# One copy of the high key rows in memory, the second made on the chip by GpSimd

## The chip, the cores and the metric

The kernel runs on the 8 cores of one Trainium2 chip. Each core computes its own two blocks of 128 tokens of the output and needs nothing from the others. The metric is the device time in microseconds of the slowest core; the median of several runs is given. A profiled execution is one run of the program, with a trace of each core.

## The reference, cut to what matters

One decoder layer over 2048 tokens of width 1024: a conditioned RMSNorm, one input projection, a sliding-window attention branch (8 query heads, 2 key heads, 64 wide), a forgetting attention branch ("fox", 8 heads of 64), both gated, merged, projected and added to the residual, and a final RMSNorm. The part that the change touches is the forgetting attention:

```python
logits = jnp.einsum('bqhd,bshd->bhqs', qb, k).astype(jnp.float32) * scale
logits = logits + cqb[..., None] - ck          # ck: running sum of log-forget gates, per head and key
mask = kpos[None, :] <= qpos[:, None]
logits = jnp.where(mask, logits, -jnp.inf)
p = jax.nn.softmax(logits, axis=-1)
out = jnp.einsum('bhqs,bshd->bqhd', p, v)
```

## The kernel before, in words

**Numbers in two parts.** Products are made in a rounded fp32 type. To keep fp32 accuracy each operand is split into a high part (rounded) and a low part (the rest), and a product is high x high + high x low + low x high.

**First stage (0 to about 253 us).** Every core normalizes all 2048 tokens in eight pairs of blocks (`PAIRS`, index n) and projects each pair onto the fox keys (four tiles `ct` of 128 rows, each two heads, `keys`) and onto the fox values (`values`). For each of the 32 key tiles VectorE sums the two halves of the product (`sum_k`, L1494), ScalarE rounds the sum to `k_hi` (`k_hi_of`, L1245), GpSimd subtracts to get `k_lo` (L807), and SP's queue stores both to memory (`store_k`, L653 and L655). `k_hi` and `k_lo` have two buffers each, so ScalarE's and GpSimd's step for tile idx waits for the stores of tile idx − 2 (`k_stored`, 5 transfers of 16 each). ScalarE's queue is in a fixed order: the rounding of values (`v_hi_of`, L1253), the squares of the next but one pair and the roundings of the next pair stand behind these steps. SP's queue holds the loads of token pairs, of weight units and the stores in a fixed order too; in the first pair the load of the third pair stands behind the stores of key tiles 0 and 1.

**How keys lie in memory and in SBUF.** The high rows of a head are stored twice (`k_hi_twice`, 4 transfers of 64 KB per tile), the low rows once (`k_lo_rows`, one of 128 KB). Each head is loaded (`load_k`) as `kA` = [high; high] (128 rows, 1024 KB) and `kB` = [low (64 rows, 512 KB); two rows of forget sums (16 KB); two mask rows]. The query tensors fit to that: `qA` = [high; low], `qB` = [high; ones], so a score is `kA`·`qA` + `kB`·`qB` (L1104, L1105). Both `kA` and `kB` have two buffers.

**Second stage (253 us on).** All engines follow one hand-written list of steps (`second_stage`); each engine executes its part of each step in the order of the list. It has: query and gate tiles; eight window heads (i = 0 to 7) with pieces of the gate tiles between them; eight fox heads (i = 8 to 15). In the turn i of a fox head PE turns the probabilities of head i (`turn_p`) in six groups and multiplies them with the values, and between these makes the six scores of head i + 1 (`score`, c = 0 to 5: c 0 and 1 for the first token block, over 1024 keys, c 2 to 5 for the second, over 2048). VectorE takes maxima and low parts, ScalarE exponentials (`exp`) and high parts, GpSimd the additions of a finished head (`head_out`), the scaling of gate rows (`inverse`), roundings of gated rows (`gate_heads`) and the low part of half a weight unit (`split`). `load_k` of head h needs head h − 2's last score (`s_done`). Loads for fox heads 0 and 1 stand in the window heads i = 1 and 5, value loads in 3 and 6, all later ones in the fox turns: keys of head i − 6 at the very start of turn i, behind the gate tile's store that ends turn 7. SP also issues the weight units, each when the buffer three units back is free.

**Queries.** `turn_q` turns two heads' queries. For fox heads ScalarE writes the high part twice (`qB`, L1362, and `qA`, L1363), and VectorE the low part to rows 64 to 127 of `qA` (L1692).

```python
eng: wait k_stored[idx % 2] >= K_STORES * (idx // 2)      # ScalarE and GpSimd, idx >= 2; K_STORES = 5 * 16
sp.wait_ge(s_done, score_no["score", NH + h - 2, 5] + 1)  # load_k, h >= 2
pe.wait_ge(k_loaded[h % 2], 48 * (h // 2 + 1))            # PE, before score c = 0
```

## Time and profile before

| | us |
|---|---|
| runs | 563.45, 527.84, 528.42 |
| median of the runs | 528.42 |
| profiled execution | 525.11 |
| span of its slowest core (core 4) | 523.3 |
| spans of the 8 cores | 512.4 to 523.3 |
| PE busy, core 4 | 456.0 (87%) |
| VectorE, ScalarE, GpSimd busy | 351.5, 253.7, 179.3 |
| transfers | 101.12 MB, mean 193 GB/s |

A span runs from the first to the last instruction of a core; the profiled execution's own time is 1.8 us longer than the longest span. PE busy time is made of pipelined products and says little by itself; what counts is where PE, or the engine that leads in a stretch, is idle and what it waits for. Busy shares are means over stages of very different kind.

### The profile page before, as it was taken

How to read it: one execution, taken by the hardware profiler on the slowest of the kernel's cores; microseconds unless marked ns; L12 is line 12 of the kernel's file. 1: busy time of each engine (PE TensorE's matmuls, PEld its weight loads, DVE VectorE, ACT ScalarE, POOL GpSimd, SP SyncE). 2: the span in 40 equal slices, each digit the busy share in tenths (PEclk: the TensorE clock that was granted, in tenths of full speed). 3: DMA queues.
4: the chain of work that ended last, by engine and by line, in shares of the span. 5: the costliest groups of instructions: out<-in, count | busy, mean ns of one | idle time of the engine just before them, and what ended most of it. 6: DMA issues, size and time to landing. Idle time of an engine off the chain costs nothing.

```text
span 523.3 us, 7596 instructions; the slowest of 8 cores (512.4 to 523.3 us)
## 1 busy us (share of the span) xinstructions
PE 456.0 (87%) x2626; PEld 382.7 (73%) x2630; DVE 351.5 (67%) x672; ACT 253.7 (48%) x481; POOL 179.3 (34%) x190
## 2 busy tenths in 40 slices
PE   2257898999999899999978999999979999999980
PEld 0145797999898889899756777777757676787760
DVE  1999866747777677773596645555667888755646
ACT  2224551515050505241554666565577989873523
POOL 3143431011111111221154844766513432357353
PEclk9996998999999999999999999999998999999996
DMA  7998468495759485543642553787997889734912
GB/s 216 327 321 258 125 166 227 125 249 131 202 144 245 130 257 156 155 122 104 189 153 95 176 187 120 196 239 252 271 254 237 262 269 262 264 106 138 270 50 80
DMA packets 54032, 101.12 MB, mean 193 GB/s; under 512 B 5781, under 2 KB 37973, under 8 KB 50134
## 3 DMA queue, kind: packets, MB, share of 16 engines
q1 hardware_dynamic: 53994, 100.63, 64.5%
q8 instruction: 21, 0.34, 0.3%
q14 instruction: 17, 0.14, 0.1%
HBM read 76.35 MB, written 24.26 MB: 192 GB/s over the span
## 4 chain that ended last, share of the span: by engine, by line
PE 36%; DVE 17%; issue 14%; DMA 13%; ACT 7%; SPq 7%; POOL 5%; ACTq 0%; POOLq 0%; DVEq 0%
PE ps L876 8%; PE ps L878 7%; PE ps L877 7%; DMA k_lo_rows<-k_lo 7%; SPq L653 6%; DMA raw<-in_w_units 4%; DVE ada_w L1509 3%; PE ps L1122 3%; DVE h_own L1486 2%; PE ps L1143 2%; DMA xt<-in_x_t 2%; ACT p L1391 2%; PE ps L903 2%; POOL wd_lo L578 2%; ACT wd_hi L1210 2%
## 5 line engine op out<-in xcount | busy, mean ns | idle before, releaser
L578 POOL TENSOR_TENSOR wd_lo<-raw,wd_hi 128x512 fp32r<-128x512 f32 (+1 forms) x44 | 72.7, 1652 | 73.9 <-ACT wd_hi L1210 72.9
L903 PE MATMUL ps<-h_ring,wk_hi 128*128 128x512 f32 x224 | 80.8, 402 | 2.2 <-DVE k_sum L1494 2.2
L807 POOL TENSOR_TENSOR k_lo<-k_sum,k_hi 128x256 fp32r<-128x256 f32 x32 | 23.3, 736 | 151.9 <-ACT k_hi L1245 151.9
L876 PE MATMUL ps<-wv_hi,h_ring 128*128 128x264 f32 (+1 forms) x224 | 64.3, 287 | 2.7 <-DVE v_st L1504 2.7
L1210 ACT ACTIVATE wd_hi<-raw 128x1024 fp32r<-128x1024 f32 x44 | 46.3, 1057 | 40.6 <-PE ps L878 29.6
L578 DVE TENSOR_TENSOR wd_lo<-raw,wd_hi 128x512 fp32r<-128x512 f32 x42 | 31.1, 744 | 48.6 <-ACT wd_hi L1210 48.2
L1245 ACT ACTIVATE k_hi<-k_sum 128x256 fp32r<-128x256 f32 x32 | 13.4, 418 | 104.0 <-DMA k_lo_rows<-k_lo 64.6
L904 PE MATMUL ps<-h_ring,wk_lo 128*128 128x256 f32 x224 | 63.5, 283 | 0.0
L877 PE MATMUL ps<-wv_lo,h_ring 128*128 128x264 f32 (+1 forms) x224 | 63.4, 283 | 0.0
L878 PE MATMUL ps<-wv_hi,h_ring 128*128 128x264 f32 (+1 forms) x224 | 63.3, 283 | 0.0
L876 PE MATMUL ps<-wd_hi,h_own 128*128 128x512 f32 (+1 forms) x144 | 57.7, 401 | 4.6 <-DVE wd_lo L578 4.3
L877 PE MATMUL ps<-wd_lo,h_own 128*128 128x512 f32 (+1 forms) x144 | 55.1, 382 | 0.0
L878 PE MATMUL ps<-wd_hi,h_own 128*128 128x512 f32 (+1 forms) x144 | 55.0, 382 | 0.0
L903 PEld LDWEIGHTS ps<-h_ring,wk_hi 128*128 128x128 f32 x224 | 42.7, 191 | 11.9 <-DVE k_sum L1494 2.5
L876 PEld LDWEIGHTS ps<-wv_hi,h_ring 128*128 128x128 f32 x224 | 42.3, 189 | 3.5 <-DVE v_st L1504 3.3
L904 PEld LDWEIGHTS ps<-h_ring,wk_lo 128*128 128x128 f32 x224 | 43.2, 193 | 0.0
L1494 DVE TENSOR_REDUCE k_sum<-ps 128x256 f32<-128x512 f32 x32 | 21.6, 690 | 31.4 <-PE ps L904 30.6
L1718 DVE TENSOR_TENSOR h_own<-ps,h_own 128x512 fp32r<-128x512 f32 x48 | 32.8, 687 | 14.4 <-ACT h_own L1401 14.2
L877 PEld LDWEIGHTS ps<-wv_lo,h_ring 128*128 128x128 f32 x224 | 42.2, 189 | 0.0
L878 PEld LDWEIGHTS ps<-wv_hi,h_ring 128*128 128x128 f32 x224 | 42.2, 188 | 0.0
L1122 PE MATMUL ps<-ident,p 128*128 128x128 f32 x224 | 34.3, 276 | 2.8 <-DVE h_own L1718 2.0
L876 PEld LDWEIGHTS ps<-wd_hi,h_own 128*128 128x128 f32 x144 | 27.2, 189 | 11.9 <-issue 3.3
(246 smaller groups left out, 1094.7 us busy)
## 6 DMA issues: line engine op xcount, KB each, us to landing
raw<-in_w_units SPq DMA_DIRECT2D x62, 512.0 KB, 4.8
ada_w<-in_ada_t SPq DMA_DIRECT2D x8, 1025.0 KB, 13.3
xt<-in_x_t SPq DMA_DIRECT2D x8, 1024.0 KB, 9.7
k_hi_twice<-k_hi SPq DMA_DIRECT2D x128, 64.0 KB, 2.5
v_parts<-v_st SPq DMA_DIRECT2D x16, 512.0 KB, 4.3
kA<-k_hi_twice SPq DMA_DIRECT2D x8, 1024.0 KB
v<-v_parts SPq DMA_DIRECT2D x8, 1024.0 KB, 7.5
k_lo_rows<-k_lo SPq DMA_DIRECT2D x32, 128.0 KB, 2.7
```

The source lines that it names most:

```text
L578: engine.tensor_tensor(lo[:, cols], raw_of(u)[:, cols], f32(hi[:, cols]), ALU.subtract).then_inc(done, 1)
L653: sp.dma_start(dst, hi[e * HD:(e + 1) * HD]).then_inc(k_stored[idx % 2], 16)
L807: gp.tensor_tensor(k_lo[:, idx % 2, :], k_sum[:, idx % 2, :], f32(k_hi[:, idx % 2, :]), ALU.subtract).then_inc(k_lo_ready, 1)
L876: nc.tensor.matmul(o, hi, w_hi, start=begin, stop=False)
L877: nc.tensor.matmul(o, hi, w_lo, start=False, stop=False)
L878: return nc.tensor.matmul(o, lo, w_hi, start=False, stop=end)
L903: nc.tensor.matmul(o, wk_hi[:, k, cols], h[:, k, :], start=(k == 0), stop=False)
L904: return nc.tensor.matmul(o[:, 0:PT_], wk_lo[:, k, cols], h[:, k, 0:PT_], start=False, stop=(k == KT - 1))
L1122: last = nc.tensor.transpose(ps[:, turn_bank[key], s * P:(s + 1) * P], p[:, i % 2, a:a + P], ident[:])
L1210: nc.scalar.activation(unit_parts(u)[0], raw_of(u), ACT.Copy).then_inc(unit_hi, 1)
L1494: nc.vector.tensor_reduce(k_sum[:, idx % 2, :], src, AX.X, ALU.add).then_inc(k_summed, 1)
L1718: nc.vector.tensor_tensor(pt_of(n)[:, :, 1, :], ps[:, turn_bank[key], :].rearrange("p (s t) -> p s t", s=4), f32(pt_of(n)[:, :, 0, :]), AL ...
```

## The change

In memory the high rows of a head are stored once: one tensor `k_parts` (head, part, 64 rows, 2048 keys) takes the place of two, and a key tile is stored by 4 transfers of 64 KB (`K_STORES` becomes 4 * 16). `load_k` fills `kA` = [high; low] with one transfer of 1024 KB, and the forget rows of `kB` with one of 16 KB. The high rows of `kB` are made by GpSimd in a new step `copy_k`, which copies rows 0 to 63 of `kA` in two halves of 1024 keys; PE waits for the first half before the second product of score c = 0 and for the second half before that of c = 4. `qA` becomes [high; high], written by ScalarE in one operation, and VectorE writes the low part to rows 0 to 63 of `qB`. In the list, `copy_k` of heads 0 and 1 stands at the end of the window heads 4 and 7; for head i − 6 it stands in the fox turn i between scores 4 and 5 of the next head, ahead of `gate_heads`. `load_k` of head 2 moves into window head 7, right behind scores 4 and 5 of fox head 0; the later ones stand behind score 5 in the turn before (head i − 5 in turn i). Values and their PSUM bank are as they were.

```diff
--- before.py
+++ after.py
@@ -166,7 +166,7 @@
         if i and nxt:
             order.append(("exp", i + 1, 0))
         elif not nxt:
-            order.extend([("score", NH, 4), ("score", NH, 5)])
+            order.extend([("score", NH, 4), ("score", NH, 5), ("load_k", 2)])
         order.extend([("value", i, 0), ("head_out", i)])
         if i:
             piece(per_head // 4)
@@ -174,7 +174,7 @@
             order.extend([("exp", NH, 2), ("exp", NH, 3)])
         if i > 1:
             piece(per_head // 4)
-        order.extend({1: [("load_k", 0)], 3: [("load_v", 0)], 5: [("load_k", 1)], 6: [("load_v", 1)]}.get(i, []))
+        order.extend({1: [("load_k", 0)], 3: [("load_v", 0)], 4: [("copy_k", 0)], 5: [("load_k", 1)], 7: [("copy_k", 1)], 6: [("load_v", 1)]}.get(i, []))
 
     last = 2 * NH - 1
     waiting = []
@@ -192,8 +192,6 @@
             value()
 
     for i in range(NH, last):
-        if i + 2 <= last:
-            order.append(("load_k", i + 2 - NH))
         turn(i, 0)
         order.extend([("exp", i, 4), ("score", i + 1, 0), ("score", i + 1, 1), ("exp", i, 5)])
         turn(i, 1)
@@ -202,12 +200,14 @@
         order.extend([("exp", i + 1, 0), ("score", i + 1, 2), ("score", i + 1, 3)])
         turn(i, 2)
         order.extend([("exp", i + 1, 1), ("score", i + 1, 4)])
+        if i + 2 <= last:
+            order.append(("copy_k", i + 2 - NH))
         if i % 2 == 0:
             order.append(("gate_heads", i // 2 - 1))
         if i == NH + 5:
             order.append(("load_gates",))
         turn(i, 3)
-        order.extend([("score", i + 1, 5), ("inverse", i)])
+        order.extend([("score", i + 1, 5)] + ([("load_k", i + 3 - NH)] if i + 3 <= last else []) + [("inverse", i)])
         if NH < i <= NH + WD:
 
             order.append(("split", U_OA + i - NH - 1))
@@ -296,8 +296,7 @@
     wd_units = [u for u in split_units if u >= WA[0]]
     wd_no = {u: n for n, u in enumerate(wd_units)}
 
-    k_twice_d = nc.dram_tensor("k_hi_twice", (NH, 2, HD, T), F32).ap()
-    kl_d = nc.dram_tensor("k_lo_rows", (W, T), F32).ap()
+    kd = nc.dram_tensor("k_parts", (NH, 2, HD, T), F32).ap()
     vd = nc.dram_tensor("v_parts", (NH, P, NB, 2 * HD), F32).ap()
     negc_d = nc.dram_tensor("negc_parts", (2, NH, T), F32).ap()
     mask_d = nc.dram_tensor("mask_rows", (2, T), F32).ap()
@@ -476,6 +475,7 @@
         g_stored = sem("gate_tile_stored")
         k_loaded = [sem(f"k_loaded{i}") for i in range(2)]
         v_loaded = [sem(f"v_loaded{i}") for i in range(2)]
+        k_copied = sem("key_hi_rows_copied")
         turned = sem("turned")
         turn_act = sem("turn_read_by_act")
         turn_free = sem("turn_bank_read")
@@ -602,7 +602,7 @@
                 eng.wait_ge(raw_loaded[raw_no[u] % RAW], 16 * (raw_no[u] // RAW + 1))
 
         FIRST_K = NP * K_TILES
-        K_STORES = 5 * 16
+        K_STORES = 4 * 16
         FIRST_V = NP * 4
 
         def first_stage_over(eng):
@@ -645,14 +645,11 @@
                     idx = n * K_TILES + ct
                     s0, s1 = PAIRS[n]
                     sp.wait_ge(k_lo_ready, idx + 1)
-                    hi, lo = (f32(x[:, idx % 2, :]).rearrange("r (s t) -> r s t", t=P) for x in (k_hi, k_lo))
                     pair = slice(s0, s1 + 1, s1 - s0)
-                    for e in range(2):
-                        for copy in range(2):
-                            dst = k_twice_d[2 * ct + e, copy].rearrange("r (s t) -> r s t", t=P)[:, pair, :]
-                            sp.dma_start(dst, hi[e * HD:(e + 1) * HD]).then_inc(k_stored[idx % 2], 16)
-                    dst = kl_d[ct * P:(ct + 1) * P, :].rearrange("r (s t) -> r s t", t=P)[:, pair, :]
-                    sp.dma_start(dst, lo).then_inc(k_stored[idx % 2], 16)
+                    for part, src in enumerate((k_hi, k_lo)):
+                        for e in range(2):
+                            dst = kd[2 * ct + e, part].rearrange("r (s t) -> r s t", t=P)[:, pair, :]
+                            sp.dma_start(dst, f32(src[e * HD:(e + 1) * HD, idx % 2, :]).rearrange("r (s t) -> r s t", t=P)).then_inc(k_stored[idx % 2], 16)
 
                 def store_v(n, b):
                     q = 2 * n + b
@@ -702,8 +699,7 @@
                     if h >= 2:
 
                         sp.wait_ge(s_done, score_no["score", NH + h - 2, 5] + 1)
-                    sp.dma_start(f32(kA[:, h % 2, :]), k_twice_d[h].rearrange("a r t -> (a r) t")).then_inc(k_loaded[h % 2], 16)
-                    sp.dma_start(f32(kB[0:HD, h % 2, :]), kl_d[ h * HD:(h + 1) * HD, :]).then_inc(k_loaded[h % 2], 16)
+                    sp.dma_start(f32(kA[:, h % 2, :]), kd[h].rearrange("a r t -> (a r) t")).then_inc(k_loaded[h % 2], 16)
                     sp.dma_start(f32(kB[HD:HD + 2, h % 2, :]), negc_d[:, h, :]).then_inc(k_loaded[h % 2], 16)
 
                 def load_v(h):
@@ -817,6 +813,14 @@
                         gp.wait_ge(last_loaded, 32)
                         gp.wait_ge(res_ready, 1 if b == 0 else 3)
                         nc.gpsimd.tensor_tensor(scaled[:, b, cols], res[:, b, cols], gf_row[:, cols], ALU.mult).then_inc(gain_by_pool, 1)
+                    elif step == "copy_k":
+                        h = what[0]
+                        gp.wait_ge(k_loaded[h % 2], 32 * (h // 2 + 1))
+                        if h >= 2:
+
+                            gp.wait_ge(s_done, score_no["score", NH + h - 2, 5] + 1)
+                        for cols in (slice(0, D), slice(D, T)):
+                            nc.gpsimd.tensor_copy(kB[0:HD, h % 2, cols], f32(kA[0:HD, h % 2, cols])).then_inc(k_copied, 1)
                     elif step == "rope_k" and what[0] == 0:
                         first_stage_over(gp)
                         va = kva[:, :, KV * HD:].rearrange("p j (g d) -> p j g d", g=KV)
@@ -1092,7 +1096,7 @@
                                 last = nc.tensor.matmul(o[:, cols], qA[SWA][0:HD, h, blk], wkB[0:HD, g, cols], start=False, stop=(b == 1))
                         else:
                             if c == 0:
-                                pe.wait_ge(k_loaded[h % 2], 48 * (h // 2 + 1))
+                                pe.wait_ge(k_loaded[h % 2], 32 * (h // 2 + 1))
                                 pe.wait_ge(mask_placed, 32)
                                 pe.wait_ge(filled, 1)
                                 pe.wait_ge(turn_free, turn_no["turn_q", FOX, h // 2] + 1)
@@ -1102,6 +1106,8 @@
                             blk, cols = slice(b * P, (b + 1) * P), slice(kc * CH, (kc + 1) * CH)
                             own = kc * CH == b * A_SLOTS * P
                             nc.tensor.matmul(o, qA[FOX][:, h, blk], kA[:, h % 2, cols], start=True, stop=False)
+                            if c in (0, 4):
+                                pe.wait_ge(k_copied, 2 * h + 1 + c // 4)
                             last = nc.tensor.matmul(o, qB[0:rows, h, blk], kB[0:rows, h % 2, cols], start=False, stop=not own)
                             if own:
                                 last = nc.tensor.matmul(o[:, 0:P], ident_b[:], tri_mask[:], start=False, stop=True)
@@ -1358,8 +1364,6 @@
                         kind, i = what
                         act.wait_ge(turned, turn_no[key] + 1)
                         src = ps[:, turn_bank[key], :].rearrange("p (e t) -> p e t", e=2)
-                        if kind == FOX:
-                            nc.scalar.activation(qB[0:HD, 2 * i:2 * i + 2, :], src[0:HD], ACT.Copy, scale=SCALE)
                         nc.scalar.activation(qA[kind][:, 2 * i:2 * i + 2, :], src, ACT.Copy, scale=SCALE).then_inc(turn_act, 1)
                     elif step == "exp":
                         i, c = what
@@ -1688,8 +1692,8 @@
                     elif step == "turn_q":
                         kind, i = what
                         dv.wait_ge(turn_act, turn_act_no[key] + 1)
-                        rows = slice(HD, P)
-                        nc.vector.scalar_tensor_tensor(qA[kind][rows, 2 * i:2 * i + 2, :].rearrange("p e t -> p (e t)"), ps[rows, turn_bank[key], :], SCALE,
+                        rows, lo = (slice(HD, P), qA[SWA]) if kind == SWA else (slice(0, HD), qB)
+                        nc.vector.scalar_tensor_tensor(lo[rows, 2 * i:2 * i + 2, :].rearrange("p e t -> p (e t)"), ps[rows, turn_bank[key], :], SCALE,
                                                        f32(qA[kind][rows, 2 * i:2 * i + 2, :]).rearrange("p e t -> p (e t)"),
                                                        ALU.mult, ALU.subtract).then_inc(turn_free, 1)
                     elif step == "turn_gate":
```

## Rows read from the trace of the kernel before

**Rows 1.** The page, chain that ended last, its lines (share of the span)
```profile
PE ps L876 8%; PE ps L878 7%; PE ps L877 7%; DMA k_lo_rows<-k_lo 7%; SPq L653 6%; DMA raw<-in_w_units 4%; DVE ada_w L1509 3%; PE ps L1122 3%; DVE h_own L1486 2%; PE ps L1143 2%; DMA xt<-in_x_t 2%; ACT p L1391 2%; PE ps L903 2%; POOL wd_lo L
```

**Rows 2.** Waits, core 4: engine, line, released by: us, times, longest us
```profile
ACT k_hi L1245 <- DMA k_lo_rows<-k_lo: 64.6, 15, 10.0
...
PE ps L876 <- DVE v_st L1504: 2.7, 3, 1.4
...
PE ps L903 <- DVE k_sum L1494: 2.2, 4, 0.5
```

**Rows 3.** Timeline, PE: start us, us, line, out<-in [idle before <-releaser]
```profile
82.07 0.61 PE L890 MATMUL ps<-ones,acc 128*128 128x1 f32 x4 [1.82 <-DVE acc L1461]
...
175.30 0.39 PE L876 MATMUL ps<-wv_hi,h_ring 128*128 128x264 f32 x1 [1.43 <-DVE v_st L1504]
...
299.20 0.50 PE L876 MATMUL ps<-wd_hi,h_own 128*128 128x512 f32 x1 [0.38 <-POOL wd_lo L578]
```

**Rows 4.** Windows, 82.1 to 86.4: us, PE, PEld, DVE, ACT, POOL busy, PEclk, DMA, GB/s
```profile
82.10:86.40 4.30, 4.30 (x16) 3.70 (x17) 2.43 (x8) 0.93 (x3) 1.42 (x2) 0.60 0.92 176
```

**Rows 5.** Timeline, SP queue, 174 to 177: start us, us, line, transfer, count
```profile
174.27 2.36 SPq L653 DMA_DIRECT2D k_hi_twice<-k_hi  x4
176.67 0.58 SPq L655 DMA_DIRECT2D k_lo_rows<-k_lo  x1
```

**Rows 6.** Tile qA_fox on cores 0, 4, 7 in turn: min/median/max ns, first to last start
```profile
L1104 PE MATMUL ps<-kA,qA_fox x48: 390/400/505, 363.8 to 440.6; 128*128 128x512 f32 x48
...
L1104 PE MATMUL ps<-kA,qA_fox x48: 390/401/752, 369.0 to 449.3; 128*128 128x512 f32 x48
...
L1104 PE MATMUL ps<-kA,qA_fox x48: 390/400/628, 367.8 to 448.5; 128*128 128x512 f32 x48
```

**Rows 7.** Cores: span and mean granted clock
```profile
core 0: 512.4 us, clock 0.976
...
core 4: 523.3 us, clock 0.974
...
core 7: 520.3 us, clock 0.976
```

**Rows 8.** Timeline, PE, 375 to 393
```profile
375.66 0.40 PE L1105 MATMUL ps<-kB,qB 67*128 67x512 f32 x1
...
379.84 0.39 PE L1105 MATMUL ps<-kB,qB 68*128 68x512 f32 x1
...
392.77 0.47 PE L1104 MATMUL ps<-kA,qA_fox 128*128 128x512 f32 x1 [3.03 <-issue]
```

**Rows 9.** Timeline, SP queue, 380 to 387
```profile
380.84 0.47 SPq L705 DMA_DIRECT2D kA<-k_hi_twice  x1
...
386.29 0.33 SPq L705 DMA_DIRECT2D kA<-k_hi_twice  x1
```

**Rows 10.** Windows, 361.7 to 392.7, columns as in rows 4
```profile
361.70:392.70 31.00, 26.52 (x135) 19.97 (x134) 20.56 (x41) 19.54 (x45) 10.80 (x16) 1.00 0.91 257
```

**Rows 11.** Groups, POOL: shapes, count | busy us, mean ns | idle before
```profile
L819 POOL TENSOR_TENSOR gates<-res,gf_row 128x1024 f32<-128x1024 f32 x1 | 2.4, 2352 | 5.3 <-DVE res L1790 5.3
...
L789 POOL CAST ident_b<-ident 128x128 bf16<-128x128 f32 x1 | 0.3, 289 | 0.1
```

**Rows 12.** Timeline, POOL, 378 to 388
```profile
378.02 0.73 POOL L851 TENSOR_TENSOR att<-moved 64x256 f32<-64x256 f32 x1 [4.83 <-issue]
...
386.96 0.73 POOL L868 TENSOR_TENSOR az_lo<-az,az_hi 128x256 fp32r<-128x256 f32 x1
```

**Rows 13.** Timeline, DVE, 258 and 387
```profile
258.64 1.33 DVE L1630 TENSOR_SCALAR soft<-soft 128x128 f32<-128x128 f32 x1
...
387.54 0.16 DVE L1713 TENSOR_REDUCE neg_m<-part_max 128x1 f32<-128x4 f32 x1
```

**Rows 14.** Timeline, PE: first products of fox head 5 with kB
```profile
423.72 0.40 PE L1105 MATMUL ps<-kB,qB 68*128 68x512 f32 x1
```

**Rows 15.** Timeline, POOL, the addition ahead of the new copies in that turn
```profile
418.97 0.72 POOL L851 TENSOR_TENSOR att<-moved 64x256 f32<-64x256 f32 x1
```

## Prediction

> **What bounds the kernel now.** I read the page first, then the waits, the timelines of PE and of SP's queue where PE idles, then other cores. The page's chain of waits is a trap here: it puts 7% of the span on the landing of the low key rows and 6% on SP's issuing of key stores [rows 1]. The waits do show ScalarE idle 64.6 us for that landing, in 15 rounding steps of keys [rows 2]. But in the first stage PE is the engine that sets the pace, and what reaches PE is small: 2.7 us in which it waits for value rows that VectorE could finish only after ScalarE, itself held by a key store, had rounded them, and 2.2 us (four times 0.5) for sums of keys [rows 2]. One more idle piece, 1.82 us, stands at 82 us, where PE waits for the sums of squares of the third token pair [rows 3]; PE then runs 4.3 us at a granted clock of 0.60, that is mostly at 1.2 GHz and not at 2.4 [rows 4].
>
> In the forgetting heads the picture is another. PE idles 3.03 us before it starts the scores of fox head 2 [rows 8]; "issue" names no releaser there, and what it waits for can only be the keys, since their transfer was issued late, at 380.84, with the next head's behind it at 386.29 [rows 9]. That this costs more than the idle time is seen across cores. From the first to the last score product core 0 takes 440.6 − 363.8 = 76.8 us, core 4 takes 80.3 and core 7 takes 80.7 [rows 6]; core 0's span is 10.9 us shorter than core 4's [rows 7]. So the stretch is worth 3.5 to 3.9 us on the slow cores, and the rest of their lag comes from before it (369.0 against 363.8) and after it.
>
> **The change part by part**, for core 4, whose span is 523.3 and whose execution took 525.1.
>
> Stores of the first stage. Each of 32 key tiles is stored by 4 transfers rather than 5; four issues take 2.36 us and the fifth 0.58, so 0.6 goes from SP's queue per tile and 128 KB from the transfers [rows 5]. All of it lies beside PE except where PE idles. (a) At 82 us the third tile pair's load is issued behind two stores, one of them in its way: the load, the squares and the sums come 0.6 earlier; 0.6 of the 1.82. (b) ScalarE waits for a store that is the second of two behind each other, so it is let go 1.2 earlier, and of the three waits for value rows, 2.7 in all with a longest of 1.4, 2.5 goes. (c) The four waits of 0.5 for sums of keys stay: they follow VectorE's own queue after PE's last value products, not a store. Sum 3.1. The clock at 82 us I leave: if the shorter gap doesn't bring it down, (1 − 0.60) × 4.3 = 1.7 more.
>
> Queries. Four ScalarE copies into the second query tensor go; VectorE writes its rows instead of the other half's, the same 64 x 512 shape, so it costs the same. This reaches PE once, in the 0.38 wait at 299 behind ScalarE, VectorE and GpSimd [rows 3]: 0.4.
>
> Loads of keys. Each head loads 1.06 MB rather than 1.59 (1024, 512 and 16 KB on the page; the 512 go). Head 2's load was behind a gate tile's store in SP's queue and is now ahead of it: it waits only for the last scores of head 0, issued at 375.66 [rows 8], so it starts near 376.1 rather than 380.8. When does it land? From 361.7 to 392.7 the transfers moved 31.0 × 257 = 8.0 MB [rows 10]; issued in that time were three key loads (4.8), three weight units (1.6), a value load (1.05) and two gate tiles (1.05), 8.4 in sum, so the queues were full and drained to the end just when PE went on. After the change two key loads (2.1), the units, the values and one or two gate tiles stand up to head 2's: 5.3 to 5.8 MB, 20.5 to 22.6 us at the same rate, so landing at 382.2 to 384.3. The load for head 3 is still issued at 386.3, after it. Later heads lie no worse: they get 2.1 MB per turn instead of 2.6, and their loads keep their time of issue.
>
> Copies. GpSimd now makes two of 64 x 1024 per head. No row has one. The nearest with one input is a CAST of 128 columns, 0.289 us; the nearest in width is the two-input one of 128 x 1024, 2.35 us [rows 11]. Bounds 0.29 and 2.35; I take half of the wide one, 1.2, as the copy reads one input. For head 2 they end at 384.3 + 2.4 = 386.7, or 389.0 at the dear end, and PE wants the first at 392.77 − 3.03 = 389.7. For head 5, say, GpSimd is free at 418.97 + 0.72 = 419.7 [rows 15], the first half is ready at 420.9 (422.0) and PE comes to it at 423.72 [rows 14]. Queued behind them on GpSimd are the rounding of the gated rows and the scaling of the gate rows, wanted heads later; cover enough. The tight place is head 1's first half: GpSimd is free at 378.75 [rows 12], ready at 379.95 (381.1), and PE comes at 379.84 [rows 8]: 0.1 (1.3). Head 0's copy stands three window heads ahead of its scores. The new wait stands in PE's queue between the two products of a score; where it is already met I count nothing, bounds 0 and 0.1 × 16 = 1.6.
>
> So the stall before head 2 goes, and core 4's stretch becomes like core 0's, less a few tenths: 76.6, gain 3.7. What is late next is ScalarE's exponentials, which set the pace of the later heads before as after.
>
> Here the Trainium skill speaks against the change. The rows first: a 128-column VectorE TENSOR_SCALAR took 1.33 us at 258.64, in a stretch where GpSimd was working, but a TENSOR_REDUCE of the maxima took 0.16 at 387.54, within GpSimd's operation from 386.96 to 387.69 [rows 12, 13]; the latter kind is what stands beside the copies. The Trainium skill, "SBUF — State Buffer", section "SBUF: two separate sides", has it that VectorE and GpSimd share one pair of ports as an exclusive lock, and that of a GpSimd operation and a VectorE one with two SBUF inputs or in a two-port mode the later is held in full. By that rule a copy could hold such an operation for its own length; the 0.16 us row doesn't show it for a reduce.
>
> Sum: 3.1 + 0.4 + 3.7 − 0.1 = 7.1, span 516.2, this execution 518.0. Core 7, by its stretch alone, comes to 520.3 − 4.1 = 516.2 [rows 6, 7] and less with the stores, so no other core takes the gain back. The runs shown have a median of 528.4, 3.3 above the profiled one. If that is a constant the result is 521.3; if it is longer stalls of this same kind, which vary between cores, it is 518.0. I take 519.5.
>
> **The rivals.**
> 1. The stall only shrinks, because the queues stay full: the head-2 keys landing after 389.7. For it: share 0.91 over 31 us [rows 10]. Against: it needs 5.8 MB in 28 us, 207 GB/s or less where 257 was seen. Then only the first-stage terms are left, 3.5: about 525.
> 2. Each copy holds VectorE's short SBUF operations (negated maxima, sums of denominators) by up to 1.2 us, and ScalarE's exponentials wait for them: 1.2 × 6 heads = 7.2, the whole gain, about 526.5. For: the 1.33 us row; against: the 0.16 us row. The Trainium skill's rule above would make this mechanism the outcome if it held for these operations.
> 3. Slower: GpSimd's half copy is later than PE in each turn. Place: the first kB product, in six heads. It decides from 423.72 − 419.7 = 4.0 us per half, and eats the 7.1 at 5.2 us; at 6 us it costs 12, giving 531.5. For: nothing but that no such copy was seen; against: the dearest row of that width is 2.35.
>
> **How the numbers follow.** Forecast 0.70, rival 1 0.14, rival 2 0.10, rival 3 0.04, others 0.02. About 2% is what a measurement of this kernel can tell from no change: below 517.8 is faster, above 539.0 slower. The forecast's own spread, 515 to 522.5 (low: the clock's 1.7 and longer stalls removed; high: 1.3 and 1.6 of the copies' bounds on the constant offset), holds 0.30 below 517.8. Same then has 0.64: 0.40 of the forecast, both partial rivals; slower 0.06, from rival 3 with the waits of PE that could bring the clock down. Range 515 to 525.5: it leaves out most of rivals 2 and 3 and the lowest tail.
>
> **What would show it.** Forecast: no idle before the first score product of head 2 on any core, all cores' stretches between 76 and 78 us, the waits for value rows under 0.5 in sum, key loads of 1024 KB issued near 376, copies of 1.0 to 1.5 us each ending before PE's second product. Rival 1: PE idle over 1 us before head 2, the copies themselves late behind the transfer. Rival 2: VectorE operations of 0.15 lasting 1 us beside a copy. Rival 3: PE waits with GpSimd's copy as releaser in every head. I am wrong if the stretch stays above 79 on the slowest core, or if PE's gap at 82 us doesn't shrink.

## The result, and the profile after

The changed kernel took 519.58 us (median of 4 runs, 518.61 to 520.05) against 528.13 for the kernel before, timed beside it. The ratio is 0.9845, with a 95% interval of 0.9816 to 0.9874: 1.5% less time, inside the 2% that the prediction called no change, and 0.1 us from the time predicted. The two further timed series of the same kernel gave 520.59 (0.9852) and 517.98 (0.9824). The ratios, unlike the medians, leave out runs in a slower state: one of the kernel before, 563.45 us, without which its median is 527.84, and two of e1 below. The sum behind the prediction fared less well than its total, as the parts below show.

The cores of the kernel after, span and mean granted clock (before: [rows 7]):

```profile
core 4: 509.9 us, clock 0.970
...
core 6: 516.6 us, clock 0.970
```

The other six lie between 511.3 (core 7) and 515.8. Core 4, on which the prediction was worked out, is now the shortest, and core 6 sets the time with a span of 516.6, where 516.2 was forecast. To see why, each core's span is cut at four instructions that the trace dates: the first key product on a ring tile (the second token pair), the last value product of the first stage (the first of its three parts), and the first and the last fox score. In us, the mean over the eight cores, one profiled execution each:

| kernel | span | start | first stage | middle | fox stretch | tail |
|---|---|---|---|---|---|---|
| before | 519.0 | 76.2 | 173.7 | 116.2 | 80.7 | 72.2 |
| before, core 4 alone | 523.3 | 74.5 | 178.3 | 116.2 | 80.3 | 74.0 |
| after | 514.0 | 77.9 | 171.2 | 116.1 | 76.1 | 72.8 |
| after, core 4 alone | 509.9 | 76.1 | 170.7 | 115.2 | 76.1 | 71.8 |
| after, core 6 alone | 516.6 | 82.8 | 170.9 | 114.9 | 76.1 | 71.9 |

The gain is in two columns: 4.6 us of the fox stretch, 2.5 of the first stage. The start, before anything that the change touches has run more than a token pair, was 1.7 longer in this pair of executions; in the other two profiles of the kernel after it was 1.2 and 0.3 longer, and over all profiles below it shows no effect of the change.

The profiled execution of the kernel before was a short one. Over all executions whose cores were recorded, the mean over the cores and the slowest core are, in us:

| kernel | executions | mean over the cores | lowest to highest | slowest core, mean |
|---|---|---|---|---|
| before, in the runs beside e1 to e10 | 35 | 520.8 | 518.7 to 523.4 | 525.6 |
| after, with e4 and e10 | 14 | 513.4 | 512.0 to 514.6 | 517.1 |
| before, beside e1 to e4 | 13 | 521.3 | 520.0 to 522.5 | 526.1 |
| e1, early loads alone | 10 | 517.0 | 516.2 to 517.6 | 522.5 |
| e3, after with a fifth store | 4 | 515.2 | 514.8 to 515.9 | 518.9 |
| e4, after again | 4 | 513.4 | 512.8 to 514.3 | 518.3 |
| e2, after with late loads | 4 | 513.2 | 512.7 to 514.1 | 517.3 |

So the change takes 7.4 us off the mean core and 8.5 off the slowest, where the pair of profiles has 5.0 and 6.7. Which stage the rest comes from no trace shows, as only one execution of the kernel before was traced. The mean over the cores also tells versions apart that the slowest core, a matter of chance among eight, does not.

The fox stretch first. Tile qA_fox, product of L1108 (L1104 before), on cores 0, 4 and 7 in turn, columns as in [rows 6]:

```profile
L1108 PE MATMUL ps<-kA,qA_fox x48: 390/400/503, 367.2 to 443.3; 128*128 128x512 f32 x48
...
L1108 PE MATMUL ps<-kA,qA_fox x48: 390/399/503, 362.0 to 438.1; 128*128 128x512 f32 x48
...
L1108 PE MATMUL ps<-kA,qA_fox x48: 390/400/509, 362.9 to 439.1; 128*128 128x512 f32 x48
```

Each takes 76.1 or 76.2 us where [rows 6] gave 76.8, 80.3 and 80.7; the longest product fell from 752 ns to 503 on core 4. Three cores that the prediction did not read were longer still before: 82.4 (core 1), 84.1 (core 3) and 84.0 (core 6). Their stall ahead of head 2 was 4.58, 6.17 and 5.42 us. Core 3, PE's timeline and its window (columns as in rows 4), and then core 6 of the kernel after:

```profile
392.85 0.77 PE L1104 MATMUL ps<-kA,qA_fox 128*128 128x512 f32 x1 [6.17 <-issue]
```

```profile
390.00:400.00 10.00, 7.15 (x31) 5.55 (x32) 4.25 (x8) 3.59 (x8) 1.68 (x2) 0.66 0.69 184
```

```profile
390.00:400.00 10.00, 9.48 (x56) 6.94 (x55) 9.01 (x19) 9.64 (x24) 6.27 (x7) 1.00 0.61 216
```

The stall came with more than its idle time, as the granted clock was lower around it: 0.66 over 10 us is (1 - 0.66) x 10 = 3.4 us more on core 3, and on core 4 the clock was 0.68 and 0.90 over the two stretches of 4 us from 392, which is 1.7 us beside the 3.03 of idle. Cores 0 and 2, with stalls of 0.55 and 1.02, kept a clock of 1.00. In the kernel after all eight cores have 1.00 from 384 to 400. Core 6 shows how the stall went. Its SP queue and its GpSimd, timeline (start us, us, line, operation, [idle before <-releaser]):

```profile
375.67 0.33 SPq L702 DMA_DIRECT2D kA<-k_parts  x1
...
380.00 0.37 SPq L740 DMA_DIRECT2D gate_rows<-g_st  x1
...
385.86 0.32 SPq L702 DMA_DIRECT2D kA<-k_parts  x1
```

```profile
377.60 0.73 POOL L855 TENSOR_TENSOR att<-moved 64x256 f32<-64x256 f32 x1 [4.83 <-issue]
378.40 2.01 POOL L823 CAST kB<-kA 64x1024 fp32r<-64x1024 f32 x2
382.20 2.03 POOL L823 CAST kB<-kA 64x1024 fp32r<-64x1024 f32 x2 [1.79 <-DMA kB<-negc_parts]
```

The load of head 2's keys is issued at 375.67, ahead of the gate tile, and not behind it as in [rows 9]. It has landed when the copies begin at 382.20, just ahead of the 382.2 to 384.3 of the prediction, and both halves are done at 384.2. PE's timeline from 362 to 395 has four gaps, none for keys:

```profile
374.24 0.50 PE L1108 MATMUL ps<-kA,qA_fox 128*128 128x512 f32 x1 [0.60 <-ACT p L1395]
381.18 0.50 PE L1108 MATMUL ps<-kA,qA_fox 128*128 128x512 f32 x1 [0.16 <-ACT p L1395]
388.24 0.63 PE L1128 MATMUL ps<-ident,p 128*128 128x128 f32 x4 [0.59 <-DVE h_own L1722]
392.86 0.74 PE L1149 MATMUL ps<-h_own,v 128*128 128x512 f32 x2 [0.15 <-ACT g_st L1419]
```

The window of [rows 10], here on core 6, now moves less, 31.0 x 239 = 7.4 MB rather than 8.0, at a share of 0.71 and not 0.91 (on core 4, as in [rows 10], 0.67); so the queues are no longer full:

```profile
361.70:392.70 31.00, 29.65 (x154) 22.42 (x154) 22.74 (x46) 20.72 (x47) 14.69 (x19) 1.00 0.71 239
```

The first stage on core 4. Waits (engine, line, released by: us, times, longest us), to be held against [rows 2]:

```profile
ACT k_hi L1251 <- DVE k_sum L1498: 47.3, 19, 6.0
ACT k_hi L1251 <- DMA k_parts<-k_lo: 43.4, 12, 8.3
...
PE ps L907 <- DVE k_sum L1498: 2.2, 4, 0.5
```

ScalarE's wait for a store went from 64.6 to 43.4 us, of which about 8 came back in its waits for sums of keys (39.4 us before, 47.3 now). PE's waits for value rows (v_st, 2.7) are gone on every core of this profile, and the four waits of 0.5 for sums of keys stayed.

### The profile page after: what moved, and what is told of

It reads as the page before. It is cut to its first block, busy times and chain, and to the rows that moved or that the text cites. A ratio compares the mean times of both kernels' runs of the same rounds, so it can differ in the third digit from the quotient of the medians.

```text
span 516.6 us, 7569 instructions; the slowest of 8 cores (509.9 to 516.6 us)
## 1 busy us (share of the span) xinstructions
PE 455.6 (88%) x2626; PEld 383.4 (74%) x2630; DVE 351.0 (68%) x672; ACT 253.0 (49%) x477; POOL 195.6 (38%) x206
## 4 chain that ended last, share of the span: by engine, by line
PE 64%; DVE 15%; ACT 7%; DMA 6%; issue 5%; POOL 1%; SPq 0%; DVEq 0%; ACTq 0%; POOLq 0%
PE ps L880 14%; PE ps L881 13%; PE ps L882 13%; PE ps L907 8%; PE ps L908 4%; DMA raw<-in_w_values 3%; PE ps L1128 3%; DMA ada_w<-in_ada_t 3%; DVE acc L1465 2%; PE ps L1149 2%; DVE ada_w L1513 2%; ACT p L1395 2%; ACT h_own L1405 1%; PE ps L1108 1%; DVE h_own L1490 1%
## 5 line engine op out<-in xcount | busy, mean ns | idle before, releaser
L907 PE MATMUL ps<-h_ring,wk_hi 128*128 128x512 f32 x224 | 79.3, 396 | 2.2 <-DVE k_sum L1498 2.2
L1251 ACT ACTIVATE k_hi<-k_sum 128x256 fp32r<-128x256 f32 x32 | 13.4, 418 | 87.4 <-DVE k_sum L1498 46.8
L1395 ACT ACTIVATE p<-ps,neg_m 128x512 f32<-128x512 f32 x48 | 32.9, 694 | 5.0 <-DVE neg_m L1717 4.7
## 6 DMA issues: line engine op xcount, KB each, us to landing
raw<-in_w_units SPq DMA_DIRECT2D x62, 512.0 KB, 4.7
ada_w<-in_ada_t SPq DMA_DIRECT2D x8, 1025.0 KB, 14.1
v_parts<-v_st SPq DMA_DIRECT2D x16, 512.0 KB, 3.6
```

Source lines behind the costliest of these rows:

```text
L907: nc.tensor.matmul(o, wk_hi[:, k, cols], h[:, k, :], start=(k == 0), stop=False)
L1395: nc.scalar.activation(p[:, r, c * CH:(c + 1) * CH], ps[:, score_bank[no], :], ACT.Exp, bias=neg_m[:, r, blk:blk + 1], accum_out=den[:, i ...
```

## The experiments

Each run's kernel is the one named, with the edit shown. "First stage" and "fox stretch" are the columns of the table above. The kernel before took 527.48 beside e1 to e4, 526.88 beside e5 to e8, and 526.96 beside e9 and e10.

**e1: the load issued earlier, and nothing else of the change.** The kernel before, its own three key transfers and five stores kept:

```diff
-order.extend([("score", NH, 4), ("score", NH, 5)])
+order.extend([("score", NH, 4), ("score", NH, 5), ("load_k", 2)])
...
-        if i + 2 <= last:
-            order.append(("load_k", i + 2 - NH))
...
-        order.extend([("score", i + 1, 5), ("inverse", i)])
+        order.extend([("score", i + 1, 5)] + ([("load_k", i + 3 - NH)] if i + 3 <= last else []) + [("inverse", i)])
```

> The kernel before with one part of the change: key loads issued early (head 2 in window head 7, later ones a step earlier). Memory still holds the high rows twice, loads are 1.59 MB, nothing is copied. My theory: the stall before head 2 was a load issued too late into full queues. Up to head 2's keys 6.3 MB then stand in the queues from 361.7 on; at 257 GB/s they have landed at 386.3, before PE wants them at 389.7: no idle, all cores' stretches of fox scores 76 to 78 us, time 4 to 5 us below the kernel before (about 523.5). Rival: the bytes decide, not the time of issue; then over 2 us of idle stay, a stretch of 79 us or more on the slow cores, time above 526.

Measured: 524.28 us (12 runs), ratio 0.9931 (0.9901 to 0.9961). The fox stretch fell to 76.0 to 76.2 on six cores, but core 1 kept 79.7 and core 5 78.5, where 76 to 78 was expected on all; the first stage stayed at 173.3. Core 1 set the time of the profiled execution. What is left of PE's stops there, and its windows (columns as in rows 4):

```profile
390.07 0.47 PE L1102 MATMUL ps<-kA,qA_fox 128*128 128x512 f32 x1 [1.17 <-ACT p L1389]
...
441.68 0.47 PE L1102 MATMUL ps<-kA,qA_fox 128*128 128x512 f32 x1 [1.98 <-ACT p L1389]
```

```profile
370.00:380.00 10.00, 9.40 (x46) 7.09 (x45) 6.20 (x13) 4.97 (x12) 2.68 (x4) 1.00 1.01 261
...
430.00:440.00 10.00, 9.26 (x54) 6.77 (x54) 8.24 (x17) 8.65 (x22) 2.61 (x4) 1.00 1.03 247
```

Both stops stand ahead of the first score product of a head, head 2 and head 7, where PE waits for keys and for ScalarE; they make 3.15 of the 3.6 us by which the stretch is too long. The trace names ScalarE, which finished last, but such stops are missing at these places on core 0, and core 5 has three of the same kind with no releaser named, 1.00, 0.49 and 0.49, ahead of later heads. With the old 1.59 MB per head core 1's transfers stand at a share of 1.01 to 1.03 in each of the seven slices of 10 us. Core 5 has 1.01 to 1.03 from 390 to 420; core 0, with 0.85 to 0.96 from 380 on, takes 76.2. So the issue alone takes away most of the stall, 4.3 of the 7.9 us that the mean over the cores falls between the kernels before and after in these series. What it leaves goes with full transfers. The kernel after, which issues at the same places and moves less, has 76.0 to 76.2 on every core; that full transfers cause the rest is read from this and from the shares.

**e2: the changed kernel, its loads issued where they were.** The reverse of e1's edit, on the kernel after.

> The changed kernel with the key loads put back to their old places (head 2 behind the gate tile's store, at 380.8 in the numbers of before). Loads are 1.06 MB and GpSimd copies. My theory: 5.8 MB from 361.7 on land near 384.3 to 385.5, copies of 1.0 us each end near 387.5: at most 1 us of idle before head 2 on the slow cores, time 519.5 to 521. Rival: the time of issue decides; then 2 to 4 us of idle and of time come back, 522 to 524, with PE waiting for the copy (GpSimd as releaser).

Measured: 519.55 us, ratio 0.9838 (0.9798 to 0.9877), the same as with the early issue, as its theory expected. Head 2's load again goes behind the gate tile (core 0):

```profile
380.45 0.38 SPq L742 DMA_DIRECT2D gate_rows<-g_st  x1
380.88 0.47 SPq L704 DMA_DIRECT2D kA<-k_parts  x1
```

and PE on that core shows no gap for it: the fox stretch is 76.0 or 76.1 on six cores, 76.8 and 77.5 on the other two, where PE stops 0.5 to 0.6 us for GpSimd's copy. The smaller load is enough by itself, nearly: the early issue is worth 0.2 us of stretch in the mean over the cores, and the mean spans, 513.2 and 513.4, don't tell the two apart. The prediction gave the gain of 3.7 to the two together, and could not have said that the place in the queue hardly matters once the bytes are gone.

**e3 and e5: a fifth store per key tile, of 128 KB and of 4 KB.** The kernel after, with a store to a spare tensor that nobody reads:

```diff
-        K_STORES = 4 * 16
+        K_STORES = 5 * 16
...
+                    dst = spare[ct * P:ct * P + 128, :].rearrange("r (s t) -> r s t", t=P)[:, pair, :]
+                    sp.dma_start(dst, f32(k_lo[0:128, idx % 2, :]).rearrange("r (s t) -> r s t", t=P)).then_inc(k_stored[idx % 2], 16)
```

(e5: 4 rows in place of 128.)

> The changed kernel with a fifth store of 128 KB per key tile again, of the low rows to a spare tensor that nobody reads. It gives the first stage the issues and the bytes of before. My theory: the first-stage part of the sum, 3.1 us, goes: time 522 to 523.5, waits for value rows and the gap at 82 us are back, the stretch of fox scores stays at 76 us. Rival: the first stage gave nothing, since PE sets its pace, and the time stays at 519.6.

> The changed kernel with a fifth store per key tile of only 4 rows (4 KB) to a spare tensor: the issue of before without its bytes. Read by the length of the first stage (first product of the second token pair to the last value product), mean over cores: 173.7 us before, 171.1 and 171.2 with the change, 172.9 with a fifth store of 128 KB. If the issue on SP's queue is what costs (my step), about 172.9 again; if the bytes are, 171.2.

Measured: e3 520.39 us, ratio 0.9868 (0.9826 to 0.9910), between the 522 to 523.5 of the theory and the 519.6 of the rival; e5, one execution, 516.68. The first stage, mean over the cores, took 172.8 us with the large store and 171.6 with the small. What that is worth is seen against all profiles: without a fifth store there are eight (after, e2, e4, e6 to e10), from 171.1 to 172.4 with a mean of 171.7; with a large one there are three, e3 at 172.8, e1 at 173.3 and before at 173.7. Counted from the start of the span to the end of the stage the gap is wider: 249.8 to 251.1 with the large store, 248.1 to 249.1 without, and e5 at 248.1. Core 4's waits with the large one, then with the small:

```profile
ACT k_hi L1254 <- DMA spare_rows<-k_lo: 60.5, 15, 9.3
...
PE ps L883 <- DVE v_st L1511: 1.3, 2, 0.9
```

```profile
ACT k_hi L1254 <- DMA spare_rows<-k_lo: 52.6, 15, 7.3
```

PE's waits for value rows, summed over the eight cores, are 8.2 us before, 5.2 in e1 and 6.0 in e3; with the small store 0.4, and without any 0 to 2.8. So the bytes of the fifth store cost the average core some 1.1 to 2 us, and its issue nothing that the one profile of e5 shows, though ScalarE itself waits longer for it (52.6 against 43.4). Term (b) had been costed by the issue, 0.6 us per tile. The slowest core hides this, 520.39 against e4's 520.59, but the mean over the cores shows it: 514.8 to 515.9 in e3, 512.8 to 514.3 in e4, 1.8 us apart in the means and with no overlap.

The gap at 82 us is not what the store decides. It is found on 12 of 24 cores with the large fifth store and on 28 of 72 in the nine profiles without, where it still reaches 1.89 and 2.16 us (e8) and 2.23 (e7). On core 0 of e2, a kernel with four stores, PE's timeline and window:

```profile
86.17 0.61 PE L896 MATMUL ps<-ones,acc 128*128 128x1 f32 x4 [1.30 <-DVE acc L1467]
```

```profile
86.20:90.50 4.30, 4.30 (x16) 3.70 (x17) 2.43 (x8) 0.93 (x3) 1.42 (x2) 0.60 0.52 180
```

**e4 and e10: the changed kernel again.**

> The changed kernel unchanged, on the same chip as the others, as their measure. Every theory: 519.6, within 1 us, stretches 76 us.

> The changed kernel itself once more, on the chip and in the rounds of e9, for a difference between the two that leaves the chip out. 519.5 to 520.6 us as in its two runs before. The ratio to the kernel before 0.984 to 0.986. If the step of e9 is worth what its first theory says, e9 stands 2 to 3.5 us under this run; under 1 us, and the version with the two moves is not told apart from the changed kernel.

Measured: e4 520.59 us, as expected; e10 517.98, under the 519.5 to 520.6 expected, so two series of one kernel lie 2.6 us apart. In the fourteen executions of this kernel whose cores were recorded, the mean over the cores lies between 512.0 and 514.6, the shortest core between 508.5 and 511.9, and the slowest between 514.2 and 519.2; the slowest was core 0, 1, 3, 5, 6 or 7, each of them more often than once but for core 0. No core is slow in itself. With e4's profile the parts say what makes one slow: the start, 80.5 on its core 0 against 74.0 on core 5, and a tail of 74.7 against 71.6.

**e6 and e7: each half copied twice, and five times.** The kernel after, each copy repeated on GpSimd ahead of the one that PE waits for:

```diff
+                            for again in range(1):
+                                again_no[0] += 1
+                                nc.gpsimd.tensor_copy(kB[0:HD, h % 2, cols], f32(kA[0:HD, h % 2, cols])).then_inc(k_again, 1)
+                                gp.wait_ge(k_again, again_no[0])
                             nc.gpsimd.tensor_copy(kB[0:HD, h % 2, cols], f32(kA[0:HD, h % 2, cols])).then_inc(k_copied, 1)
```

> The changed kernel with every half copy made twice (2.1 us per half rather than 1.03, the same result). My theory: hidden, since the half may take 4.0 us; only head 1's first half is late, by under 1 us: stretch of fox scores 76 to 77 us, time within 1 us of 520. Rival (copies hold VectorE's operations by the shared ports): each added us of copy costs, 1 us x 8 heads x 2, stretch 80 us or more, and VectorE operations of 0.15 us lasting about 1 us.

> The changed kernel with every half copy made five times (about 5.2 us per half). My theory: now over the 4.0 us that a turn leaves for the first half and the 8.6 for both: 1.2 to 1.8 us per turn in six turns and 3.8 to 4.6 at head 1, stretch of fox scores 86 to 93 us, time 530 to 537, with GpSimd's copy as what PE waits for in every turn. If the slack is larger than I read it, under 5 us in all.

Measured: e6, one execution, 519.75 us, as expected; e7 558.81, ratio 1.06 (1.0557 to 1.0644). In e6 the stretch is 76.9 to 77.0 on every core. The added 0.9 stand in one place, head 1's first half, which the prediction had named as the tight place; timeline of PE, core 7 (GpSimd's two copies of that half begin at 378.63 and 379.72, each 1.03 us):

```profile
380.81 0.49 PE L1117 MATMUL ps<-kB,qB 68*128 68x512 f32 x1 [1.00 <-POOL kB L829]
```

With copies this short the later heads lose nothing. What a longer one costs them was read wrongly, as e7 shows: its stretch is 109 us, far above the expectation. Core 5, one turn of GpSimd and PE's gap in it:

```profile
409.92 0.73 POOL L861 TENSOR_TENSOR att<-moved 64x256 f32<-64x256 f32 x1
410.71 4.67 POOL L827 CAST kB<-kA 64x1024 fp32r<-64x1024 f32 x4
415.44 1.03 POOL L829 CAST kB<-kA 64x1024 fp32r<-64x1024 f32 x1
416.43 4.33 POOL L827 CAST kB<-kA 64x1024 fp32r<-64x1024 f32 x4
420.82 1.03 POOL L829 CAST kB<-kA 64x1024 fp32r<-64x1024 f32 x1
421.84 0.60 POOL L845 TENSOR_SCALAR z<-z,rec 128x64 f32<-128x64 f32 x2
422.52 1.30 POOL L580 TENSOR_TENSOR wd_lo<-raw,wd_hi 128x512 fp32r<-128x512 f32 x1
423.90 1.29 POOL L855 TENSOR_TENSOR moved<-g_st,moved 64x512 f32<-64x512 f32 x1
425.27 0.72 POOL L861 TENSOR_TENSOR att<-moved 64x256 f32<-64x256 f32 x1
```

```profile
416.53 0.79 PE L1117 MATMUL ps<-kB,qB 68*128 68x512 f32 x1 [3.70 <-POOL kB L829]
```

From one addition of L861 to the next are 15.35 us, of which 11.1 are copies; the rest is GpSimd's own work of the turn, without a gap, and from 410 to 485 GpSimd is busy 14.1 to 14.3 of every 15 us. In the kernel after a turn takes 10.2 us, by the issue of the key loads at 375.67 and 385.86. So GpSimd has become the engine that sets the turn. A wait at one product, 5.4 us of copy less 4.0 of slack, is not what such a delay costs once everything behind the copies on that engine is late too, and with it the start of the next copies. The window heads suffer too: the middle is 123.4, 7 us longer, and on core 5 PE waits 5.65 us ahead of 367.80 for the low half of a weight unit that stands behind head 0's copies on GpSimd.

**e8: the first gap behind the first stage.** In the kernel after PE idles 2.83 us ahead of 268.85 on core 6, for the low half of a weight unit that VectorE makes behind the logarithm of the forget gates. The edit moves that logarithm's last part by one product and the sums after it by one:

```diff
-        (0, 4): [("log_forget", 2)], ... (1, 0): [("forget_sums",)], (1, 1): [("rope_k", 1)],
+        (0, 5): [("log_forget", 2)], ... (1, 1): [("rope_k", 1), ("forget_sums",)],
```

> A version meant to be faster than both: the changed kernel with VectorE's last part of the forget gates moved behind the next weight unit's low half, and PE's sums of them one piece later. In the changed kernel PE idles 2.8 us near 266 us for that low half, which stands behind 5 us of small VectorE operations, three of them 1.3 us long beside a GpSimd operation where they take 0.23 alone. Theory: the 2.8 us idle goes and at most 1 us comes back at the sums: the time between the first stage's end and the first fox score, 116.2 us in the mean, falls by 2 to 3, time 517 to 518. Rival: what is late next in the chain of forget gates (rows stored, loaded as mask rows) takes it back: no change in that time.

Measured: 517.43 us (6 runs), ratio 0.9824 (0.9788 to 0.9860). The middle is 115.6 as a mean and the gap didn't go: it is 2.46 to 2.50 on all cores, against 2.83 to 2.85 on seven in the kernel after, now behind VectorE's fill of qB (core 2):

```profile
265.88 1.76 DVE L1653 MEMSET qB<- 64x2048 f32 x1 [0.48 <-issue]
267.67 0.69 DVE L578 TENSOR_TENSOR wd_lo<-raw,wd_hi 128x512 fp32r<-128x512 f32 x1
```

The 2 to 3 us expected did not come.

**e9: that fill moved as well**, from ahead of the unit's low half to behind the second half of the keys' rotation:

```diff
-        (1, 1): [("rope_k", 1), ("forget_sums",)],
+        (1, 1): [("rope_k", 1), ("fill_q",), ("forget_sums",)],
```

> The changed kernel with the last part of the forget gates' logarithm one product later and their sums one later, as in e8, and now also VectorE's fill of qB's lower half (L1653 there, 1.76 us at 265.88 on core 2) six groups later, behind the second half of the keys' rotation, where VectorE stood idle for 1.83 us ahead of 276.02. The wait for the first stage's end stays where it was. Theory (the low half of the weight unit stood behind the fill): TensorE's 2.46 us ahead of 268.42 fall by the fill's 1.76 less the 0.48 of issue, to some 0.7 to 1.2, and the stretch between the first stage and the first fox score from 115.6 to some 114.2; the time 516 to 517.5, some 1.3 us under e8's and 2 to 3.5 under the changed kernel's in the same call. Rival (the stretch is set by ScalarE's high halves, which come at their own pace, so that what one gap loses the next one takes): the gap shrinks, those at 276 to 280 grow by as much, and the time is within 0.7 us of e8's 517.4.

Measured: 520.08 us, ratio 0.9857 (0.9821 to 0.9893), beside 517.98 for the changed kernel. The times of both theories missed; the rival was right that what one gap loses others take, but they take more. The mean over the cores is 514.4 to 517.2 in e9's six executions and 512.0 to 514.6 in e10's. The middle is 118.3 as a mean over the cores and 119.6 or more on cores 0, 3 and 4; the changed kernel's three profiles have 115.9 to 116.3, with no core above 118.8. PE's timeline on core 0, VectorE's, and the windows:

```profile
266.36 0.50 PE L880 MATMUL ps<-wd_hi,h_own 128*128 128x512 f32 x1 [0.54 <-DVE wd_lo L578]
271.99 0.50 PE L880 MATMUL ps<-wd_hi,h_own 128*128 128x512 f32 x1 [2.02 <-DVE wd_lo L578]
278.70 1.09 PE L1053 MATMUL ps<-ident,p 128*128 128x128 f32 x4 [3.65 <-DVE c_lo L1649]
```

```profile
275.25 1.76 DVE L1653 MEMSET qB<- 64x2048 f32 x1 [0.49 <-DVE p L1685]
...
278.26 0.29 DVE L1649 SCALAR_TENSOR_TENSOR c_lo<-ps,c_hi 128x128 fp32r<-128x128 f32 x1
```

```profile
275.00:278.00 3.00, 0.04 (x1) 0.00 (x0) 2.72 (x2) 1.06 (x1) 1.27 (x1) 0.85 0.00 0
278.00:282.00 4.00, 3.30 (x10) 2.79 (x11) 1.80 (x5) 0.60 (x1) 0.00 (x0) 0.50 0.58 168
282.00:286.00 4.00, 4.00 (x17) 3.25 (x16) 0.68 (x1) 1.52 (x2) 0.00 (x0) 0.76 0.02 8
```

The gap that was aimed at fell to 0.54, a new one of 2.02 came at 272, and the one ahead of the cumulated forget sums, 0.88 on core 0 in the kernel after, grew to 3.65 (1.7 on three of the eight cores): the fill stands at 275.25 to 277.01 in the very queue that makes c_lo at 278.26. PE then worked at 1.2 GHz from 278 to 282 (granted clock 0.50) and partly to 286 (0.76), which is (1 - 0.50) x 4 + (1 - 0.76) x 4 = 3.0 us more. Such falls of the clock are found in this region of the changed kernel too, but less of them. VectorE's idle 1.83 us at that place, on which the move rested, were no room: the trace of e8 ends them with a high half of ScalarE, which in turn waits for a product of PE, and when the products come earlier, so does the work that the fill now delays. That this is the whole of the loss is not shown. No version here beats the changed kernel by more than the runs can tell: e8's 517.43 stands against 519.58, 520.59 and 517.98.

## Why the prediction came out as it did

**Stores, sum 3.1: the mechanism in part, the size by chance.** Core 4's first stage fell from 178.3 to 170.7, that is by 7.6 where 3.1 was summed. (a), 0.6 of the gap at 82 us: the gap of 1.82 is not on core 4 any more, and with it went the 4.3 us at a clock of 0.60, the 1.7 that was left out. But this is not shown to be the change's doing: the gap was missing on three cores before and is there on two now, and the kernels with four stores have it up to 2.23 us long, as seen above. (b), 2.5 of 2.7, held on core 4: the waits for value rows are gone, all 2.7, and on the average core 1.0 went. (c) held to the digit, 2.2 in four. That makes 1.8 + 1.7 + 2.7 = 6.2 of the 7.6, of which 3.5 is luck of the core; where the remaining 1.4 went is open. The reason behind (b) was another than the one given: e3 and e5 say that the bytes of the fifth store held the stage, not its issue of 0.6, on which (a) and (b) were worked out. Over the eight cores the stage gained 2.5 in this pair of profiles, and 1.1 to 2 by the comparison above. Core 4 had been the worst of its execution by 3.3 us, as core 2 was in e1 (177.3), core 0 in e8 (175.2) and core 3 in e7 (176.2), each with a gap of 1.8 to 2.4 us near 82: one long stage on some core comes by chance, and the prediction took it for the kernel's.

**Queries, 0.4.** The middle fell by 1.0 on core 4 and by 0.1 as a mean over the cores, which lie between 114.9 and 118.8. No run tells this term from nothing.

**Loads and stall, 3.7: the best step.** 4.2 on core 4, 4.6 as a mean, 76.0 to 76.2 on all cores, at the low end of the 76 to 78 forecast. The size was read on cores 4 and 7; cores 1, 3 and 6 gained 6.4 to 8.0. Issue at 375.67 for 375.66 + 0.4, landing at 382.2 or just before. That the smaller loads alone do nearly all of it (e2) and that the early issue alone leaves two cores in eight slow (e1) was not in it.

**Copies, 1.2 us each.** A half took 1.03 us, within the bounds of 0.29 and 2.35; the choice of half the two-input row came out 16% high. Head 1's first half, named as tight, is met: PE's product of kB comes at 379.49, and 0.2 us of a weight load's wait is all that the trace lists for it. The slack stated for the later heads was right for a copy of 2.1 us (e6) and useless for 5.4 (e7). By rival 3's way of counting, six times what exceeds 4.0 us, a half of 5.4 us costs 8 us; e7 lost 39 against the kernel after, 33 of them in the fox stretch. The place was right, but the sum left out GpSimd's own queue.

**Rival 2, VectorE held by a copy: not for what stands beside the copies.** On core 6 a maximum is reduced within the copy from 382.20 to 384.23, at 382.42, in 0.16 us as in [rows 13]; all reductions of this line have 155 to 158 ns against 155 to 159 before. Nor does e7 show it, with GpSimd copying most of the time: in its fox stretch (core 5) the reductions of scores take 685 ns in the mean against 682 before, and the low parts of probabilities 688 against 687. Yet the mechanism is real for the other kind of row. In e8, core 2, VectorE and GpSimd side by side:

```profile
256.19 1.33 DVE L1634 TENSOR_SCALAR soft<-soft 128x128 f32<-128x128 f32 x1
...
261.19 1.32 DVE L1637 TENSOR_SCALAR soft<-soft 128x128 f32<-128x128 f32 x1
262.54 0.23 DVE L1638 TENSOR_SCALAR soft<-soft 128x128 f32<-128x128 f32 x1
```

```profile
255.63 1.81 POOL L578 TENSOR_TENSOR wd_lo<-raw,wd_hi 128x512 fp32r<-128x512 f32 x1 [14.29 <-ACT wd_hi L1216]
258.96 3.47 POOL L578 TENSOR_TENSOR wd_lo<-raw,wd_hi 128x512 fp32r<-128x512 f32 x2 [1.52 <-ACT wd_hi L1216]
```

An operation of one kind and shape takes 0.23 us when GpSimd is idle and 1.33 when GpSimd was there first, and ends 0.08 us behind it both times (257.52 after 257.44, 262.51 after 262.43). The Trainium skill, "SBUF — State Buffer", section "SBUF: two separate sides", states an exclusive lock by which the later of two such operations waits, and its section "Who interferes with whom" has it that a tensor_scalar can take part in the lock and a tensor_reduce on this chip never does. The rows agree with both. The prediction drew on the first section alone; with the second its rival, for which it named reductions, deserved less than its 0.10.

**The sum over cores.** The span came out at 516.6 for 516.2 by luck of composition, and the time at 519.58 for 519.5 by a further choice: the 1.5 us added for the runs above the profiled one were a midpoint between two readings, not worked out. Core 4 lost 13.4 us, -1.6 in the start, 7.6 in the first stage, 1.0 in the middle, 4.2 in the fox stretch and 2.2 in the tail, and stopped mattering; core 6 lost its stall as well but began its second token pair at 82.8, 7.6 us later than before. The check of the other cores looked at core 7 alone and at spans. The step that failed is that the start is a constant of a core: it varies between 73.6 and 82.8 over cores and executions, and once stall and stores were gone it decided which core is last. Of the two readings of the 3.3 us between the profile and the median before, a constant or longer stalls, the record speaks for the second in part: the mean over the cores was 519.0 in the profiled execution and 520.8 over the 35 others, and the change took 7.4 us off it, not 5.0.

What delays the start is only followed so far: core 6 of the kernel after waited 17.8 us in seven times for scaled tokens of the first pair, core 7 15.2 us, and in the three slices of 10 us between 30 and 60 the granted clock was 0.60 to 0.94 on both. No run changed it.

## What to carry to other kernels

Cut the span of every core at a few dated instructions before summing a change on one core: terms read on the slowest core are its own, and when they go another core takes over. Compare two versions by the mean over the cores of several executions as well: here it separates 1.8 us that the slowest core hides. Where a transfer lands late, ask first whether the queues around it have room; here, with fewer bytes the place of its issue hardly mattered, and with full queues an earlier issue left two cores of eight behind. Price a stall with the clock behind it and not by its idle time alone. The idle time of an engine ahead of a wait need not be slack to fill, and a slack read at one product does not price an operation that all later work of its engine queues behind.

## What the runs showed of the hardware

- A GpSimd copy with rounding, 64 x 1024, takes 1030 to 1041 ns, alone or with PE, VectorE and the transfers at work: about 1.0 ns a column. The two-input operations of 128 x 1024 took 2352 ns [rows 11], 2.3 ns a column.
- The lock between VectorE and GpSimd depends on the kind of operation: 0.23 us became 1.33 for a 128 x 128 TENSOR_SCALAR, and a reduction of 0.16 us kept its time.
- A gap of 3.65 us in PE was followed by a granted clock of 0.50 over the next 4 us and 0.76 over 4 more, which adds 3.0 us. Before the change, stalls of 1.82 to 6.17 us ahead of head 2 (six cores) came with a granted clock of 0.50 to 0.68 in the worst stretch of 4 us, and stalls of 0.55 and 1.02 (two cores) with 1.00 throughout. The length of the gap alone did not decide: early in the first stage one of 1.89 was followed by 1.00 over 4.3 us (e8, core 0), one of 1.30 by 0.60 (e2, core 0).
